# Seven block products in place of eight for the projections of the heads

## The edit

Two pieces make a couple: (u, z), (q, k), (va, v). Rows and weights are split in halves over k and the 288 tokens in two halves of 144 columns, and a couple is computed as seven block products of 8 matmuls of 144 columns (56 instead of 32 of 288). Sums of hT's blocks are made once, ahead of the loop, in the space of x, which is loaded again in the last head. VectorE makes four sums of weight blocks per couple (128 partitions x 1024 columns each). ScalarE copies each product from PSUM to SBUF, GpSimd adds them up, and the activation functions of u, z and va become passes of their own over SBUF. A ring slot is loaded again when its whole couple is done. Some semaphores are merged.

```diff
-FILL = [15, 9, 12, 9] + [3, 2] * 5 + [2, 2] + [4, 4, 4, 4, 3]
-FILL.append(PIECES * KT - sum(FILL))
-LAST_FILL = [8, 3, 6, 5] + [3, 2] * 2 + [2, 1] * 4 + [3] * 6
+COUPLES = ((U, Z), (Q, K), (VA, V))
+P1, P2, P6, P7, P5, P3, P4 = range(PRODUCTS)
+FILL = [26, 16, 21, 16] + [5, 4] * 2 + [5, 3] + [5, 4] + [5, 3] + [4, 3] + [7, 7, 7, 7, 5]
+FILL.append(HEAD_PRODUCTS * KH - sum(FILL))
+LAST_FILL = [14, 5, 11, 9, 5, 4, 5, 3] + [2, 1] * 4 + [3] * 6
...
+            class Products:                                   # TensorE
...
+                    pe.wait_ge(prod_a, snap(h * HEAD_PRODUCTS + (HEAD_PRODUCTS + max(0, PRODUCTS * i + j - 1))))
...
+                        weights, rows = {
+                            P1: (w_half(first, 0), hT[:, 0:KH, 0:HALF]), P2: (w_half(first, 1), hT[:, KH:, 0:HALF]),
+                            P6: (fT2, fS2), P7: (w_half(second, 0), hT[:, 0:KH, HALF:]), P5: (fT1, fS1),
+                            P3: (w_half(second, 1), fS4), P4: (w_half(first, 0), hT[:, KH:, HALF:])}[j]
+                        last = mm(ps[:, (PRODUCTS * i + j) % 2, 0:HALF], weights[:, k, :], rows[:, k, :], k == 0, k == KH - 1)
...
+                half_sum(first, 0, product[P1], product[P2]).then_inc(prod_p, 1)          # GpSimd
+                pool.tensor_tensor(product[P6], product[P1], product[P6], ALU.add).then_inc(prod_p, 1)
+                pool.tensor_tensor(product[P7], product[P6], product[P7], ALU.add).then_inc(prod_p, 1)
+                half_sum(second, 1, product[P7], product[P5]).then_inc(prod_p, 1)
+                pool.tensor_tensor(product[P6], product[P6], product[P5], ALU.add).then_inc(prod_p, 1)
+                half_sum(second, 0, product[P6], product[P3]).then_inc(prod_p, 1)
+                half_sum(first, 1, product[P7], product[P4]).then_inc(prod_p, 1)
...
+                def product_out(i, j):                        # ScalarE
+                    act.wait_ge(piece_mm, snap(h * HEAD_PRODUCTS + (AHEAD + n + 1)))
+                    if j == P1:
+                        act.wait_ge(prod_p, snap(h * HEAD_PRODUCTS + (HEAD_PRODUCTS + PRODUCTS * i)))
+                    f(product[j], ps[:, n % 2, 0:HALF]).then_inc(prod_a, 1)
...
+            seq(lambda: tt(fS1, hT[:, 0:KH, HALF:], hT[:, KH:, HALF:], ALU.add),         # VectorE, once
+                lambda: tt(fS2, fS1, hT[:, 0:KH, 0:HALF], ALU.subtract),
+                lambda: tt(fS4, hT[:, KH:, 0:HALF], fS2, ALU.subtract))
+            def formed(i, n, h1, count):                      # VectorE, per couple
+                    last = tt(fT1, w_half(second, 0), w_half(first, 0), ALU.subtract)
+                    last = tt(fT2, w_half(second, 1), fT1, ALU.subtract)
+                    last = tt(w_half(second, 0), w_half(second, 1), w_half(second, 0), ALU.subtract)
+                    last = tt(w_half(first, 0), w_half(first, 1), fT2, ALU.subtract)
...
                 st(out=S2, in0=S1, scalar=eG[:, 2 * P - 1:2 * P], in1=ps[:, 7, P:2 * P], op0=ALU.mult,
                    op1=ALU.add).then_inc(E["S2_r"], 1)
+                next_form(1)
+                next_form(2)
                 v.wait_ge(E["dS_mm"], h1)
```

More of the change, by code:

```diff
@@ L91, with product_step @@
 FIRST_SCALED = 3
-FILL = [15, 9, 12, 9] + [3, 2] * 5 + [2, 2] + [4, 4, 4, 4, 3]
-FILL.append(PIECES * KT - sum(FILL))
-LAST_FILL = [8, 3, 6, 5] + [3, 2] * 2 + [2, 1] * 4 + [3] * 6
-def piece_at(fill):
-    return [next(n for n in range(len(fill)) if sum(fill[:n + 1]) >= KT * (i + 1)) for i in range(PIECES if fill is FILL else PIECES - AHEAD)]
+HALF = TOK // 2
+KH = KT // 2
+COUPLES = ((U, Z), (Q, K), (VA, V))
+PRODUCTS = 7
+P1, P2, P6, P7, P5, P3, P4 = range(PRODUCTS)
+HEAD_PRODUCTS = PRODUCTS * len(COUPLES)
+FORMS = 4
+FILL = [26, 16, 21, 16] + [5, 4] * 2 + [5, 3] + [5, 4] + [5, 3] + [4, 3] + [7, 7, 7, 7, 5]
+FILL.append(HEAD_PRODUCTS * KH - sum(FILL))
+LAST_FILL = [14, 5, 11, 9, 5, 4, 5, 3] + [2, 1] * 4 + [3] * 6
+def product_step(fill, i, j):
+    return next(n for n in range(len(fill)) if sum(fill[:n + 1]) >= KH * (PRODUCTS * i + j + 1))
 def tail_slot(c):
@@ L266, in trunk, with w_half @@
         CTs = w(SAMPLE)
+        held = Carve((x[:, :, :].rearrange("p t d -> p (t d)"), 3 * D_MODEL))
+        fS1, fS2, fS4 = (held(KH, HALF) for _ in range(3))
+        fT1, fT2 = (held(KH, P) for _ in range(2))
+        late_products = sb("late_products", [P, 3 * HALF])
+        product = [held(HALF) for _ in range(4)] + [late_products[:, j * HALF:(j + 1) * HALF] for j in range(3)]
+        def w_half(s, hi):
+            return slot(s).rearrange("p (k n) -> p k n", k=KT)[:, KH * hi:KH * hi + KH, :]
         gb_rows = nc.dram_tensor("gb_rows", (HEADS, 2 * TOK), F32).ap()
@@ L341, in trunk @@
         piece_mm, piece_ev = sem("piece_mm"), sem("piece_ev")
+        prod_a, prod_p, act_r, form_r = sem("prod_a"), sem("prod_p"), sem("act_r"), sem("form_r")
         G = sems("out_used", "out_mm", "out_add", "parts_cp", "parts_mm", "xT_mm", "xT_cp", "squared")
@@ L423, in out_chunk, with head @@
                              w_out[:, 4 * kk:4 * kk + 4, q * 512:(q + 1) * 512]).then_inc(ring_in[c % SLOTS], 16)
-            def head(h, pieces, inputs):
+            def head(h, couples, inputs):
                 snap = (lambda v: v) if isinstance(h, int) else sp.snap
@@ L431, in head, with couple @@
                 h1 = snap(h + 1)
[L433 to L439, removed]
+                def couple(i):
+                    if i < couples:
+                        sp.wait_ge(piece_mm, snap(h * (HEAD_PRODUCTS) + (AHEAD + PRODUCTS * (i + 1))))
+                        for s in COUPLES[i]:
+                            load_piece(s, snap(h * P + ((2 if i else 1) * P + piece_col[s])))
                 if inputs:
@@ L447, in head @@
                     sp.dma_start(cv_s[:, bass.ds(c[s], P)], csT[27 * s + PAD:27 * (s + 1), :]).then_inc(E["cs_st"], 16)
-                piece(0)
-                piece(1)
+                couple(0)
                 sp.wait_ge(E["vn_r"], h1)
@@ L453, in head @@
                     for cc in range(4, PIECES):
-                        sp.wait_ge(piece_mm, (HEADS - 1) * PIECES + cc + 1)
+                        sp.wait_ge(piece_mm, AHEAD + HEAD_PRODUCTS * (HEADS - 1) + PRODUCTS)
                         out_chunk(cc)
-                piece(2)
+                    sp.wait_ge(prod_p, HEAD_PRODUCTS * HEADS + PRODUCTS)
+                    sp.dma_start(x[:, 0, :], x_prompt[:, 0, :]).then_inc(ld["ld_x0"], 16)
+                    sp.dma_start(x[:, 1, :], x_prompt[:, 1, :]).then_inc(ld["ld_x1"], 16)
+                    sp.dma_start(x[0:SAMPLE, 2, :], d["x_sample"].rearrange("b l n -> (b l) n")).then_inc(ld["ld_x2"], 16)
                 if inputs:
@@ L468, in head @@
                     load_delta(h1)
-                piece(5)
+                couple(2)
             with sp.Fori(0, HEADS - 2) as h:
-                head(h, PIECES, True)
-            head(HEADS - 2, PIECES - AHEAD, True)
+                head(h, 3, True)
+            head(HEADS - 2, 1, True)
+            sp.wait_ge(piece_mm, AHEAD + HEAD_PRODUCTS * (HEADS - 1))
             for c in range(4):
-                sp.wait_ge(piece_mm, (HEADS - 1) * PIECES + c + 1)
                 out_chunk(c)
@@ L583, in _, with half_sum @@
             pool.wait_ge(M["go"], 1)
+            pool.wait_ge(piece_ev, AHEAD)
+            pool.tensor_tensor(passed[:, :], zero_p[:, :], zero_p[:, :], ALU.add).then_inc(prod_p, HEAD_PRODUCTS)
+            def half_sum(s, half, a, b):
+                if s > V:
+                    return pool.tensor_tensor({VA: vaT, U: uT, Z: zs}[s][:, half * HALF:(half + 1) * HALF], a, b, ALU.add)
+                if half == 0:
+                    return pool.tensor_tensor(raw[:, s, PAD:PAD + HALF], a, b, ALU.add)
+                n = PROMPT - HALF
+                pool.tensor_tensor(raw[:, s, PAD + HALF:S_AT], a[:, 0:n], b[:, 0:n], ALU.add)
+                return pool.tensor_tensor(raw_s[:, s, :, PAD:], a[:, n:].rearrange("p (b c) -> p b c", c=SEQ_LEN),
+                                          b[:, n:].rearrange("p (b c) -> p b c", c=SEQ_LEN), ALU.add)
@@ new lines, in couple, with evicted, summed @@
+            def couple(h, i, snap):
+                first, second = COUPLES[i]
+                h1 = snap(h + 1)
+                def evicted(j):
+                    pool.wait_ge(prod_a, snap(h * HEAD_PRODUCTS + (HEAD_PRODUCTS + PRODUCTS * i + j + 1)))
+                def summed(n):
+                    pool.wait_ge(prod_p, snap(h * HEAD_PRODUCTS + (HEAD_PRODUCTS + PRODUCTS * i + n)))
+                if i:
+                    pool.wait_ge(E["cs_r"], h1)
+                    pool.wait_ge(E["conv_r"], h1)
+                if i == 2:
+                    pool.wait_ge(E["in_T"], snap(h * 3 + 3))
+                evicted(P2)
+                half_sum(first, 0, product[P1], product[P2]).then_inc(prod_p, 1)
+                evicted(P6)
+                pool.tensor_tensor(product[P6], product[P1], product[P6], ALU.add).then_inc(prod_p, 1)
```

(166 more changed lines are left out.)

13 lines of the change are left out of this document (5 added, 8 removed).

## The computation

```python
h = rms_norm(x, g_mix)
proj = h @ w_in
a_u, a_v, qkv, z, a_dec, b_beta = jnp.split(proj, [s1, s2, s3, s4, s5], axis=-1)
u = gelu(a_u); v_a = group_layer_norm(gelu(a_v), g_v)
out_a = chunk_spatial_gate(u, v_a, w_s, b_s)
qkv, new_buf = short_conv(qkv, conv_buf, conv_w)
q, k, v = split(qkv); q, k = l2_norm(q), l2_norm(k)
o, s_new = gated_delta_rule(q, k, v, g, beta, s0)
out_b = rms_norm(o, g_out) * silu(z)
x = x + concatenate([out_a, out_b]) @ w_out
x = x + hier_moe(rms_norm(x, g_ffn))      # 32 experts, two per token
x = x + (p @ w_ple) * sigmoid(rms_norm(x, g_ple) @ w_ple_gate)
y = rms_norm(x, g_final)
```

## Where the time went without the edit

| | |
|---|---|
| median of 3 runs | 1844.43 us (1842.49 to 1844.59) |
| profiled execution | 1844.91 us, span 1843.1 us |
| TensorE busy over the span | 1746.2 us (95%) |
| VectorE, ScalarE, GpSimd busy | 538.8, 388.1, 19.4 us |
| 200 to 500 us (heads): TensorE busy | 296.5 of 300 us |
| same stretch: VectorE, ScalarE, GpSimd busy | 127.4, 125.3, 0 us |
| 780 to 1000 us (experts): moved by DMA | 427 GB/s |

### Its profile

One profiled execution on the slowest core, in us unless ns is written; L12 is line 12 of the kernel. 1 busy time (PEld: TensorE's weight loads), 2 busy tenths in 40 slices (PEclk: granted clock), 3 DMA queues, 4 the chain that ended last, 5 costly groups with the idle time before them and its releaser, 6 DMA issues.

```text
span 1843.1 us, 22455 instructions
## 1 busy us (share of the span) xinstructions
PE 1746.2 (95%) x7892; PEld 895.8 (49%) x7892; DVE 538.8 (29%) x1676; ACT 388.1 (21%) x912; POOL 19.4 (1%) x37
## 2 busy tenths in 40 slices
PE   8999999999989999999999998999999989998998
PEld 6777777777765334333333333333333333333443
DVE  3443443543442002123312231223212330322113
ACT  1433542452441113201010001001100111101303
POOL 0000000000000000000000000000000000000000
PEclk9999999999999999999999999999999999999999
DMA  9343443444332824899999999999999999999411
GB/s 301 86 133 98 136 132 82 137 128 113 83 127 90 341 92 177 329 427 427 427 427 427 427 428 427 427 427 427 428 427 427 426 427 426 425 425 381 165 46 52
DMA packets 209630, 522.38 MB, mean 283 GB/s; under 512 B 18800, under 2 KB 139624, under 8 KB 158192
## 3 DMA queue, kind: packets, MB, share of 16 engines
q1 hardware_dynamic: 199328, 516.29, 71.8%
q0 software_dynamic: 2304, 4.86, 0.7%
q10 hardware_dynamic: 7968, 0.83, 0.3%
HBM read 521.58 MB, written 12.28 MB: 290 GB/s over the span
## 4 chain that ended last, share of the span: by engine, by line
PE 74%; DMA 19%; DVE 3%; ACT 2%; issue 1%; SPq 0%; DVEq 0%; ACTq 0%
PE ps L612 70%; DMA ring<-in_w_down_dram 18%; PE ps L615 3%; DVE ring L1769 1%; ACT ring L1264 1%; DVE hb L1896 1%; DMA pp_rows<-hb 1%; PE ps L1120 0%; DVE ring L1765 0%; SPq L507 0%; DMA x<-in_x_prompt_dram 0%; ACT hb L1264 0%; PE ps L780 0%; DVE mixT L1904 0%; PE ps L776 0%
## 5 line engine op out<-in xcount | busy, mean ns | idle before, releaser
L612 PE MATMUL ps<-ring,hT 128*64 128x512 f32 x2048 | 456.0, 595 | 25.8 <-DMA ring<-in_w_up_dram 25.7
L612 PE MATMUL ps<-ring,mixT 128*64 128x512 f32 (+2 forms) x1408 | 365.5, 597 | 39.0 <-DMA ring<-in_w_down_dram 27.9
L612 PE MATMUL ps<-hT,ring 128*128 128x288 f32 x1440 | 384.2, 413 | 0.0
L612 PEld LDWEIGHTS ps<-hT,ring 128*128 128x128 f32 x1440 | 264.4, 192 | 66.6 <-issue 1.9
L612 PEld LDWEIGHTS ps<-ring,hT 128*64 128x64 f32 x2048 | 146.1, 137 | 308.7 <-issue 306.0
L612 PEld LDWEIGHTS ps<-ring,mixT 128*64 128x64 f32 (+2 forms) x1408 | 125.6, 144 | 242.9 <-issue 241.7
L612 PE MATMUL ps<-ring,hb 128*128 128x512 f32 (+2 forms) x448 | 138.5, 551 | 0.0
L612 PE MATMUL ps<-mixT,wpT 128*128 128x512 f32 (+1 forms) x384 | 130.3, 601 | 0.0
L1264 ACT ACTIVATE hT<-ps 128x512 f32<-128x512 f32 (+1 forms) x76 | 37.6, 495 | 330.0 <-PE ps L612 244.3
L612 PEld LDWEIGHTS ps<-ring,hb 128*128 128x128 f32 (+2 forms) x448 | 60.7, 166 | 77.6 <-issue 74.9
L2089 DVE TENSOR_TENSOR x<-x,ps 128x512 f32<-128x512 f32 x128 | 87.8, 688 | 24.1 <-PE ps L612 22.4
(11 more groups left out here) (255 smaller groups left out, 1113.9 us busy)
## 6 DMA issues: line engine op xcount, KB each, us to landing
ring<-in_w_gate_dram SPq DMA_DIRECT2D x128, 1024.0 KB, 22.5
ring<-in_w_up_dram SPq DMA_DIRECT2D x128, 1024.0 KB, 24.4
ring<-in_w_down_dram SPq DMA_DIRECT2D x128, 1024.0 KB, 21.9
ring<-in_w_in_dram SPq DMA_DIRECT2D x48, 1024.0 KB, 5.6
ring<-in_w_out_dram SPq DMA_DIRECT2D x16, 1024.0 KB, 11.0
ring<-in_w_ple_gate_dram SPq DMA_DIRECT2D x16, 1024.0 KB, 13.3
hb<-in_state_delta_dram SPq DMA_DIRECT2D x8, 512.0 KB, 5.3
out_dram<-hb SPq DMA_DIRECT2D x8, 512.0 KB, 4.1
```

The lines of the kernel that those rows point to most:

```text
L612: return pe.matmul(out, lhsT, rhs, start=start, stop=stop)
```

## Forecast, written ahead of the run

TensorE was taken to bound the heads; 33 to 45 us of matmul savings shrank to net 2 us a head, 14 in all, less some 5 for sums ahead of the first head: 9 us gained, 1835 us, range 1815 to 1858.

## On the chip

Change in run time: +0.57%.

The changed kernel took 1854.15 us (1851.67 to 1856.0, four runs) against 1843.62 us for the kernel before beside it: 1.0057 times as long, 95% interval 1.0044 to 1.0069. It became slower, by 10.5 us.

The account below looks back on a forecast made before the run.

Parts of the forecast that it names:

- A record is paid by its columns: TensorE's projection matmuls in the heads: time follows columns, so 144 columns take 130 to 135 ns, gaining 4.5 to 6.2 us a head.
- At the change of heads the smaller fill returns nothing: From state update to normalised k, 53 of 168 half-size filler matmuls gain nothing: about 1.8 us of a head's 5.5.
- The two sums of weights ahead of the state update: VectorE's two sums, up to 1.6 us each, in a gap of 2.26 us ahead of the state update: about 0.7 us added.
- Net 2 us a head: Gain left per head after the unreturned fills, VectorE's sums and the evictions: 2 us, 14 in all.
- Evictions cost 1 us: Evictions through ScalarE and GpSimd, 21 per head in place of six: another 1 us a head, a guess.
- the way to slower by evictions: Evictions queue behind ScalarE's chain, products wait with two banks: 3 us more a head, 1856 us; slower overall had chance 0.25.
- The sums ahead of the first head take some 5 us back: Sums made before the first head opens cost some 5 us of the 14 us gained in the heads.

## Review

### Why the prediction was wrong

It forecast 1835 us and a gain; the kernel took 1854.15 us. The range held the time, the side was wrong.

**The main cause.** In the new order of products TensorE stands 4.46 us in every head, until VectorE has one of its sums of weights, and its granted clock falls to the lower level, 1.2 of 2.4 GHz, for some microseconds. The forecast has no term for this wait and none for the clock. With unused matmuls put into that wait, everything else in its place, the kernel took 1843.22 us, 0.9996 times the kernel before: the whole slowdown of 10.5 us was gone, and a head took 66.4 us in place of 68.2. So the clock made the change a loss. In the head read, the granted clock is 0.58 over the 4.7 us behind the wait, and 1.00 with the unused matmuls. The Trainium skill, "TensorE: Matmul & The Clock Gate", section "What's actually happening", says that the engine's clock is gated to 1.2 GHz when it has idled and goes to 2.4 GHz when busy. The trace agrees, with 0.58 behind the wait and 1.00 where TensorE was kept busy in it.

**A record is paid by its columns: right.** 130 to 135 ns were forecast for a record of 144 columns (a matmul is two records); 48 in a row took 5.88 us, 122.5 ns each, and all 230 in the long part of the head read (from the transposes of k to the next state update) took 29.4 us without the waits, 128 ns each. The 260 ns taken for a record of 288 columns was that of a short group: 42 in a row took 10.29 us, 245 ns each, and the 132 of the same part 33.1 us, 251 each.

**"At the change of heads the smaller fill returns nothing": right ahead of the sums of squares, not behind them.** Ahead of them TensorE waits in both kernels. Behind them, with the clock held by unused matmuls, the first transpose of k came 4.89 us after the sums of squares in place of 5.63, and it followed the fill and not k, which VectorE had ready 1.2 us earlier. The two sums of weights ahead of the state update took 1.23 and 1.33 us where up to 1.6 was forecast, and delayed it by 0.39 us (2.99 us from the VectorE step before it in place of 2.60) and not by 0.7. By the forecast's own figures, two of 1.6 us in a gap of 2.26, that term would have been up to 0.9.

**"Net 2 us a head": wrong, and here the prediction failed.** It took the chain at the change of heads as fixed, 12.05 us from the state update to the sums of squares, and asked only what the fill inside it was worth. It did not ask what the change puts into each engine's order inside that stretch. Three things went wrong there:
- The first fill, 26 half-size matmuls, reaches two matmuls into the fourth product of a couple, which needs VectorE's third sum of weights, and VectorE has that sum behind the convolution and the layer norm. The sums of squares then stand 2.03 us behind it though their input is ready. With the sums cut to 2 columns the wait of 4.46 us was still 3.2: it is mostly the place that holds, not the work.
- ScalarE's third eviction comes ahead of the table load for SiLU, which so runs behind the convolution: 1.29 us. The Trainium skill, "TensorE: Matmul & The Clock Gate", section "Architectural detail: the array is 16× 32×32, not 1× 128×128", says that ScalarE's queue is strictly in order; the trace agrees, the table load starting at 336.61 us, when the eviction has ended.
- The clock falls behind the wait: 2.1 us in the head read (7.62 us from the fourth product to the transposes of k, and 5.49 with the unused matmuls). Half a microsecond of it lies in the 2.03 above.

In the head read the change of heads is 4.24 us longer, 3.37 up to the sums of squares and 0.87 behind them, where the slow clock takes back more than the smaller fill returns. The long part of the head gained 2.36 us; over seven heads the net is a loss of 1.37 us each, 9.6 us. With the first two undone (the fourth product behind the sums of squares, the third product evicted behind the squares) the kernel took 1839.61 us, a gain of 0.22%, and the stretch was back at 12.15 us. With the first undone and the clock held by unused matmuls it took 1839.1 us, 65.7 us a head against 66.8 in the kernel before.

**"Evictions cost 1 us" and the way to slower by evictions: wrong in kind.** TensorE waits 0.4 us a head for an eviction. What an eviction cost lay on ScalarE, in the table load that it held up: the chain queued behind an eviction, not the evictions behind the chain. The 1856 us given for that way is near the measured time by chance: the cause is another.

**"The sums ahead of the first head take some 5 us back": wrong.** The first head opens at 57.6 us, 0.9 us earlier than before. Why they cost nothing there was not followed.

**What stays open.** In the kernel with both orders mended, heads in which the clock held took 65.23 us and the mean head 65.95. Seven times the difference is 5 us, so about 1834.6 us with the clock held throughout: an estimate, not run. In the long part of a head the product records take 3.7 us less (29.4 us for 33.1), and the part is 2.36 us shorter. Of the rest, 0.4 us are waits for an eviction, 0.3 us for VectorE, and 0.39 us the two sums ahead of the next state update; some 0.3 us were not followed.

### What to carry to other kernels

When work is re-cut, ask for each engine what now stands ahead of the critical instruction in its own order: a fill that runs two matmuls into a product whose input comes late holds up all that is queued behind it, and an eviction ahead of a table load moves that load. Price a new idle time of TensorE by the wait and by the slower clock behind it; putting unused matmuls into the wait is a quick way to tell the two apart. A count that was tuned for one granularity (here the list of fills) has to be cut at the borders of the new one.

### What was not expected of the hardware

The same wait does not always cost the clock. With the fourth product behind the sums of squares, TensorE waited 3.62 us in two heads before the same work; behind the sums of squares sixteen records took 1.96 us in the one and 3.50 us in the other. With both orders mended the wait is only 2.32 us, and the records behind it still ran slow in four of the six heads that have it. Which heads it hits was not explained by any run.

GpSimd's adds got longer while VectorE summed. Timeline of GpSimd, first in the kernel after, then in the one with the sums cut to 2 columns:

```profile
324.29 1.14 POOL L611 TENSOR_TENSOR ring<-x,late_products 128x112 f32<-128x112 f32 x1 [2.85 <-ACT late_products L1372]
325.39 1.24 POOL L612 TENSOR_TENSOR ring<-x,late_products 128x32 f32<-128x32 f32 x1
```

```profile
319.93 0.42 POOL L611 TENSOR_TENSOR ring<-x,late_products 128x112 f32<-128x112 f32 x1 [2.86 <-ACT late_products L1372]
320.31 0.26 POOL L612 TENSOR_TENSOR ring<-x,late_products 128x32 f32<-128x32 f32 x1
```

1.14 us against 0.42 for the same add, 1.24 against 0.26 for the next; the two long ones lie beside VectorE's sums of 1024 columns at 323.92 and 325.18 us, which in the other kernel have 2 columns. The Trainium skill, "GPSIMD Engine Reference", section "1. Specifications", says that GpSimd's SBUF interfaces are shared with VectorE and that it contends with VectorE instructions of two SBUF inputs; the trace agrees, with 1.14 and 1.24 us beside the sums and 0.42 and 0.26 without. No wait of another engine in the trace is put down to GpSimd, so it cost TensorE nothing that shows.
